# Twenty-four attention heads placed inside the levels of a delta rule's matrix inverse

### What does this kernel compute?

```python
    o_a = sparse_index_attention(q, k, v, q_idx, k_idx, w_idx).reshape(B, T, A_WIDTH)
    o_b = gated_deltanet(b_qkv, b_z, b_beta, b_a, conv_w, a_log, dt_bias, delta_norm_w)
    h = h + jnp.concatenate([o_a, o_b], axis=-1) @ w_out
    return h + moe_ffn(rms_norm(h, norm_ffn_w), w_router, b_router, w_gate_up, b_gate_up,
                       w_down, b_down)
# of sparse_index_attention, for 128 queries at a time (topk = 128):
        _, idx = lax.top_k(iscore, topk)
        p = jax.nn.softmax(jnp.concatenate([s_met, s_sel], axis=-1), axis=-1).astype(v.dtype)
# of chunk_gated_delta_rule:
    t_inv = lax.linalg.triangular_solve(a_mat + eye, jnp.broadcast_to(eye, a_mat.shape),
                                        left_side=True, lower=True, unit_diagonal=True)
```

### Which lines change?

The 24 heads of tiles 0 to 2 go into the first 24 levels. In level `at`, TensorE makes the scores of head `at`, VectorE masks them, ScalarE takes the exponential of head `at - 1`, TensorE transposes it, and head `at - 2` is multiplied with the values; each engine's step has its source in the level before. Scores use one PSUM bank and transposes and outputs another, and each head's output is copied out by ScalarE. Of the 48 top-k steps, 10 run where VectorE waits for the gates ahead of the delta rule, 2 in each level of the short chunk, and 8 in the levels of each long chunk (1, 2, 3, 1, 0, 1). The two copies of `feed` move from VectorE to ScalarE, but for chunk 0. Filler products (`keep_awake`) stay with the 8 heads of tile 3, the only ones left behind the delta rule.

```diff
+
+        EARLY = (NT - 1) * AH
+        STEPS_AT = {1: 1, 2: 2, 3: 3, 4: 1, 5: 0, 6: 1}
+        early_prob = [r3[:, 6720 + 400 * b:6720 + 400 * b + 400] for b in range(2)]
+        early_pT = [r3[:, 7520 + 512 * b:7520 + 512 * b + 512] for b in range(2)]
...
+            def feed(c):
+
+                n = chunk_len(c)
+                act_e.wait_ge(f_ps, c)
+                own(A(F_GB[0:n, :, :], gg[0:n, c, :].unsqueeze(2).to_broadcast([n, 4, P]), ACT.Copy))
+                A(F_RK[0:n, :, 0:n], rqk[0:n, c, 4:8].unsqueeze(2).to_broadcast([n, 4, n]), ACT.Copy).then_inc(f_in, 1)
+
...
+            def early_exp(q):
+
+                w, hh = META + P * (q // AH + 1), q % AH
+                act_e.wait_ge(a_msk, q + 1)
+                A(early_prob[q % 2][:, 0:w], early_prob[q % 2][:, 0:w], ACT.Exp, scale=-1.0, bias=qmax[:, hh:hh + 1],
+                  accum_out=qsums[q // AH % 2][:, hh:hh + 1]).then_inc(a_exp, 1)
+
+            def early_turned(q):
+
+                w = P * (q // AH + 1)
+                act_e.wait_ge(a_pT, q + 1)
+                A(early_pT[q % 2][:, 0:w], ps[4][:, 0:w], ACT.Copy).then_inc(a_pTc, 1)
+                A(early_pT[q % 2][0:META, 384:512], ps[4][0:META, 384:512], ACT.Copy).then_inc(a_pTc, 1)
+
+            def early_output(q):
+
+                j, hh = q // AH, q % AH
+                act_e.wait_ge(a_ops, q + 1)
+                A(oab[:, j, AD * hh:AD * hh + AD], ps[4][:, 0:AD], ACT.Copy).then_inc(a_oev, 1)
 
...
             decays(0)
             for c in range(5):
@@ -840,6 +873,14 @@
                     for g in range(2):
                         act_e.wait_ge(f_Yps, 2 * levels_before(c, lv) + g + 1)
                         A(F_Y[0:n, pair(g), 0:n], Y_bank(g, n), ACT.Copy).then_inc(f_Y, 1)
+                    at = levels_before(c, lv)
+                    if 0 <= at - 1 < EARLY:
+                        early_exp(at - 1)
+                    if 0 <= at - 2 < EARLY:
+                        early_turned(at - 2)
+                        early_output(at - 2)
+                    if c < 4 and lv == 2:
+                        feed(c + 1)
                     if c and lv == 3:
...
-            attn_exp(0)
-            for q in range(NT * AH):
+            attn_exp(EARLY)
+            for q in range(EARLY, NT * AH):
...
@@ -1166,6 +1207,9 @@
             own(V.tensor_tensor(st1, st4, st2, ALU.max), d_stat)
             dve.wait_ge(a_stat, 1)
             own(V.reciprocal(rqk[:, :, :], rqk[:, :, :]))
+            for steps in range(10):
+                top_k(steps)
+            steps = 10
             dve.wait_ge(a_stat, 2)
...
+            def early_mask(q):
+
+                j, hh = q // AH, q % AH
+                w = META + P * (j + 1)
+                dve.wait_ge(a_sc, q + 1)
+                own(V.tensor_tensor_reduce(early_prob[q % 2][:, 0:w], ps[3][:, 0:w], visible[j], -AD ** -0.5, 3.0e38,
+                                           ALU.add, ALU.min, qmax[:, hh:hh + 1]), a_msk, wait=False)
+
+            def early_normalize(j):
+
+                dve.wait_ge(a_oev, AH * (j + 1))
+                own(V.reciprocal(qinv, qsums[j % 2]))
+                o = oab[:, j, 0:AW].rearrange("p (a d) -> p a d", a=AH)
+                own(V.tensor_tensor(o, o, bc(qinv.unsqueeze(2), [P, AH, AD]), ALU.mult), a_on)
+
...
@@ -1293,13 +1356,14 @@
                     if lv != levels(c)[-1]:
                         dve.wait_ge(f_Dps, full_updates(c, lv) + 1)
                         own(V.tensor_tensor(F_D[0:n, :, 0:n], F_D[0:n, :, 0:n], bank(6, n)[:, :, 0:n], ALU.subtract), f_Dd, wait=False)
+                    at = levels_before(c, lv)
+                    if at < EARLY:
+                        early_mask(at)
 
                     if lv == 1:
                         head_rest(c)
                     if c and lv == 2:
                         residual(c - 1)
-                    if c < 4 and lv == 2:
-                        feed(c + 1)
                     if c and lv == 4:
                         new_state(c - 1)
                     if c < 4 and lv == (3 if c == 0 else 5):
@@ -1308,6 +1372,11 @@
                         outputs(c - 1)
                     if c < 4 and lv == levels(c)[-1]:
                         head_matrix(c + 1)
+                    for _ in range(2 if c == 0 else STEPS_AT[lv]):
+                        top_k(steps)
+                        steps += 1
+                    if at >= 10 and (at - 10) % AH == 0:
+                        early_normalize((at - 10) // AH)
                 if c < 4:
                     start_inverse(c + 1)
...
+            for q in range(EARLY, NT * AH):
+                j, hh = q // AH, q % AH
+                w = META + P * (j + 1)
+                dve.wait_ge(a_sc, q + 1)
+                own(V.tensor_tensor_reduce(prob[q % 3][:, 0:w], psum[:, 1024 * (q % 2):1024 * (q % 2) + w], visible[j], -AD ** -0.5, 3.0e38,
+                                           ALU.add, ALU.min, qmax[:, hh:hh + 1]), a_msk, wait=False)
+                if hh % 2:
+                    gated_norm(hh // 2)
...
+            def early_scores(q):
+
+                j, hh, rows = early_heads(q)
+                pe.wait_ge(a_msk, q)
+                M(ps[3][:, 0:META + P * (j + 1)], qT[rows, hh // 2, P * j:P * j + P], kT[rows, hh // 2, 0:META + P * (j + 1)],
+                  start=True, stop=True).then_inc(a_sc, 1)
+
+            def early_transposes(q):
+
+                j = q // AH
+                pe.wait_ge(a_exp, q + 1)
+                if q:
+                    pe.wait_ge(a_oev, q)
+                for b in range(j + 1):
+                    TR(ps[4][:, P * b:P * b + P], early_prob[q % 2][:, META + P * b:META + P * b + P], ident())
+                TR(ps[4][0:META, 384:512], early_prob[q % 2][:, 0:META], ident()).then_inc(a_pT, 1)
+
+            def early_outputs(q):
+
+                j, hh, _ = early_heads(q)
+                pe.wait_ge(a_pTc, 2 * q + 2)
+                o = ps[4][:, 0:AD]
+                for b in range(j + 1):
+                    M(o, early_pT[q % 2][:, P * b:P * b + P], vA[:, b, AD * hh:AD * hh + AD], start=(b == 0), stop=False)
+                M(o, early_pT[q % 2][0:META, 384:512], vM[:, AD * hh:AD * hh + AD], start=False, stop=True).then_inc(a_ops, 1)
...
@@ -1780,6 +1866,9 @@
                         for b in range(2):
                             i = M(Y_bank(g, n)[:, b, :], F_E[lv][0:n, 2 * g + b, 0:n], F_Dt[c % 2][0:n, 2 * g + b, 0:n], start=True, stop=True)
                         i.then_inc(f_Yps, 1)
+                    at = levels_before(c, lv)
+                    if at < EARLY:
+                        early_scores(at)
                     pe.wait_ge(f_Dd, full_updates(c, lv))
                     for g in range(2):
                         pe.wait_ge(f_Y, 2 * levels_before(c, lv) + g + 1)
@@ -1790,6 +1879,8 @@
                         for hh in range(BH):
                             i = M(ps[6][0:n, P * hh:P * hh + n], F_Y[0:n, hh, 0:n], F_D[0:n, hh, 0:n], start=True, stop=True)
                         i.then_inc(f_Dps, 1)
+                    if 0 <= at - 2 < EARLY:
+                        early_outputs(at - 2)
 
                     if c and lv == 2:
                         key_state(c - 1)
@@ -1801,6 +1892,8 @@
                         head_products(c + 1)
                     if c < 4 and last:
                         rest_products(c + 1)
+                    if 0 <= at - 1 < EARLY:
+                        early_transposes(at - 1)
             pe.wait_ge(f_Dt, transposed_updates(5) - 1)
             key_state(4)
             new_values(4)
@@ -1838,8 +1931,6 @@
             def attn_outputs(q):
                 j, hh = q // AH, q % AH
                 pe.wait_ge(a_pTc, 2 * q + 2)
-                if hh == 0 and j:
-                    pe.wait_ge(a_on, j)
                 o = ps[7][:, AD * hh:AD * hh + AD]
                 for b in range(j + 1):
                     M(o, pT[q % 2][:, P * b:P * b + P], vA[:, b, AD * hh:AD * hh + AD], start=(b == 0), stop=False)
@@ -1847,13 +1938,13 @@
                 if hh == AH - 1:
                     i.then_inc(a_o, 1)
 
-            attn_scores(0)
-            attn_scores(1)
-            for q in range(NT * AH):
+            attn_scores(EARLY)
+            attn_scores(EARLY + 1)
+            for q in range(EARLY, NT * AH):
                 if q + 2 < NT * AH:
                     attn_scores(q + 2)
                 attn_transposes(q)
-                if q:
+                if q > EARLY:
                     attn_outputs(q - 1)
             attn_outputs(NT * AH - 1)
 

...
-            attn_scores(0)
-            attn_scores(1)
-            for q in range(NT * AH):
+            attn_scores(EARLY)
+            attn_scores(EARLY + 1)
+            for q in range(EARLY, NT * AH):
                 if q + 2 < NT * AH:
                     attn_scores(q + 2)
                 attn_transposes(q)
-                if q:
+                if q > EARLY:
                     attn_outputs(q - 1)
```

(48 more changed lines are left out.)

### Where does the old version spend its time?

How to read it: one execution, slowest core, us unless ns; L and a number is a source line. 1 busy time by engine, 2 the same in 40 slices (tenths; PEclk the granted TensorE clock), 3 DMA queues, 4 the chain that set the end, 5 groups by cost and what they waited for, 6 DMA issues and landing times.

```text
span 1933.1 us, 27858 instructions
## 1 busy us (share of the span) xinstructions
PE 1796.7 (93%) x8343; PEld 1375.8 (71%) x8343; DVE 1441.9 (75%) x2029; ACT 1096.0 (57%) x1497; POOL 237.8 (12%) x289
## 2 busy tenths in 40 slices
PE   4999857777999899999999999999999999999996
PEld 4986726676564567777777777777777777777774
DVE  4556645667933568888888888888888878888886
ACT  4443241113332247677777767767767777776774
POOL 0000001220000101211211211211111121121121
PEclk8999957889999679999999999999999999999998
DMA  7102120000023179999999999999999999999998
GB/s 259 66 1 73 54 88 1 0 12 1 1 65 137 45 227 355 347 376 372 334 371 375 339 368 376 358 356 371 363 347 374 372 327 373 373 344 365 369 353 315
DMA packets 141391, 483.50 MB, mean 250 GB/s; under 512 B 19234, under 2 KB 20468, under 8 KB 141140
## 3 DMA queue, kind: packets, MB, share of 16 engines
q1 hardware_dynamic: 129328, 449.18, 61.4%
q0 software_dynamic: 11888, 33.72, 7.4%
q10 hardware_dynamic: 132, 0.03, 0.0%
HBM read 468.71 MB, written 26.21 MB: 256 GB/s over the span
## 4 chain that ended last, share of the span: by engine, by line
PE 79%; DVE 11%; DMA 5%; ACT 3%; issue 2%; SPq 1%; POOL 0%; DVEq 0%; ACTq 0%; POOLq 0%
PE psum L1966 15%; PE psum L1967 14%; PE psum L1968 14%; PE psum L1954 8%; DMA ring<-in_w_down 4%; PE psum L1876 3%; PE psum L1940 2%; DVE ring L1157 2%; PE psum L1973 1%; PE psum L1947 1%; PE psum L1607 1%; PE psum L1609 1%; PE psum L1608 1%; PE psum L1570 1%; DVE small L1156 1%
## 5 line engine op out<-in xcount | busy, mean ns | idle before, releaser
L1482 DVE TENSOR_TENSOR w_lo<-ring,w_hi 128x1024 fp32r<-128x1024 f32 x698 | 822.7, 1220 | 176.9 <-ACT w_hi L900 172.6
L900 ACT ACTIVATE w_hi<-ring 128x1024 fp32r<-128x1024 f32 x698 | 712.5, 1055 | 133.1 <-DMA ring<-in_w_down 61.3
L1966 PE MATMUL psum<-w_hi,xe_hi 128*128 128x512 f32 x924 | 390.6, 423 | 0.0
L1968 PE MATMUL psum<-w_hi,xe_lo 128*128 128x512 f32 x924 | 361.3, 391 | 0.0
L1967 PE MATMUL psum<-w_lo,xe_hi 128*128 128x512 f32 x924 | 360.4, 390 | 0.0
L1967 PEld LDWEIGHTS psum<-w_lo,xe_hi 128*128 128x128 f32 x924 | 173.8, 188 | 49.5 <-issue 16.1
L1966 PEld LDWEIGHTS psum<-w_hi,xe_hi 128*128 128x128 f32 x924 | 173.8, 188 | 49.4 <-issue 14.8
L1966 PE MATMUL psum<-w_hi,actT_hi 128*128 128x512 f32 x462 | 201.2, 435 | 0.1
L1968 PEld LDWEIGHTS psum<-w_hi,xe_lo 128*128 128x128 f32 x924 | 173.4, 188 | 37.6
L1967 PE MATMUL psum<-w_lo,actT_hi 128*128 128x512 f32 x462 | 183.4, 397 | 0.0
L1968 PE MATMUL psum<-w_hi,actT_lo 128*128 128x512 f32 x462 | 181.9, 394 | 0.0
(11 more groups left out here) (364 smaller groups left out, 2735.5 us busy)
## 6 DMA issues: line engine op xcount, KB each, us to landing
ring<-in_w_gate_up SPq DMA_DIRECT2D x540, 512.0 KB, 9.4
ring<-in_w_down SPq DMA_DIRECT2D x264, 512.0 KB, 9.9
ring<-in_w_in SPq DMA_DIRECT2D x6, 2048.0 KB, 16.8
ring<-in_w_out SPq DMA_DIRECT2D x2, 2048.0 KB, 15.4
acc<-h POOLq DMA_DIRECT2D x8, 512.0 KB, 5.1
ring<-in_x SPq DMA_DIRECT2D x4, 512.0 KB, 9.1
h<-in_x SPq DMA_DIRECT2D x4, 512.0 KB, 6.9
xs<-r POOLq DMA_DIRECT2D x4, 512.0 KB, 3.4
```

The lines of the kernel that those rows point to most:

```text
L900: A(w_hi[s % RING][:, :], raw_piece(n), ACT.Copy).then_inc(w_hi_ready, 1)
L1482: V.tensor_tensor(w_lo[s % RING][:, :], raw_piece(split_piece_number(s)), f32(w_hi[s % RING][:, :]), ALU.subtract)\
L1966: M(o, hi[:, kk], wh[:, c], start=False, stop=False)
L1968: ins = M(o, lo[:, kk], wh[:, c], start=False, stop=(k == 7))
```

### What were the times without the change?

| | us |
|---|---|
| measured time, median of 3 | 1936.52 (1936.11 to 1936.57) |
| the profiled execution: time, span | 1934.99, 1933.1 |
| first update in a level of the short chunk | from 287.74 |
| delta rule: a middle long chunk; last long chunk with the end of the state updates | 384.5 to 422.8; 422.8 to 463 |
| attention, heads of tiles 0 to 2 | 463 to 534 |
| attention, heads of tile 3 | 534 to 568 |
| the experts | from about 690 to the end |

### Did it help?

New time over old: 0.9845, so faster.

The changed kernel takes 1909.17 us (1906.98 to 1912.47, 4 runs), the kernel before beside it 1936.32 (1929.93 to 1936.57, 4 runs); the ratio is 0.9845, with a 95% interval of 0.9806 to 0.9884. The two profiled spans are 1933.1 and 1905.4 us, 27.7 apart.

A forecast was written before the change was run, and what follows sets the result against it. It took VectorE to bound the 71 us stretch and no engine to be full in a delta chunk. Saved: 71 - 38 = 33, less 3 overlooked, 30, giving 1906 us, with 1890 to 1924 to hold 8 times in 10.

The forecast's parts named there:

- VectorE bounds the stretch of 24 heads: From 463 to 534 us, VectorE was taken as the bound, busy 67.42 of 71.00 us with masks and top-k steps.
- The stretch of 71 us goes as a whole: Behind the delta rule, ahead of the output projection: the whole 71 us was to be removed and reach the end.
- A long chunk gets 6 to 8 us longer, 28 in all: Four long chunks of the delta rule: moved work only partly fits idle TensorE and VectorE time, adding 28 us.
- The short chunk 5: Short chunk of the delta rule: was to get 5 us longer.
- The gates 2 to 3: VectorE's 7.35 us wait for the gates: ten steps of about 1 us there were to add 2 to 3 us.
- Filling tile 3 anew 2 to 3: Attention of tile 3: filling its pipeline anew was to add 2 to 3 us.
- The clock may give 1 to 3 us a chunk: TensorE's granted clock of 0.89 in the chunk may rise with fuller work, worth 1 to 3 us; left as margin.
- The sum: Whole kernel: 71 us removed less 38 added saves 33, less 3 for what is overlooked, 30.
- the 3 us kept in hand: Whole kernel: 3 us taken off the 33 us saving for anything overlooked.
- The strongest way to a slower kernel: Longer chains of waits between three engines add 3 us in 24 levels; kernel about 1941 us; slower given 0.04.

### Why was the prediction right, and where it was off?

The forecast was 1906 us, with 1890 to 1924 as its range, and 1909.17 us were measured. Direction, size and range hold; the diagnosis of what bounded the kernel, and the two largest terms that were added, were off.

**What the kernel gained from, outright.** Behind the delta rule, the 24 heads of tiles 0 to 2 filled some 71 us in which VectorE (67.4 of 71.0 us busy) and TensorE (67.9) were full together; attention there is 70.7 us shorter without them. Inside the delta rule, all that work lengthens it by 43.4 us, from 176.3 to 219.7, and the gates ahead of it by 2.9. That is 24.4 us net. Behind the change 4.2 us more went, 3.0 of them in groups of the output projection that happened to get more of the full clock, and the experts gave 0.9 back: 27.7 us between the two profiled executions. Of the 27.3 us gained between the delta rule's start and the end of attention, 10.4 (10.1 in the delta rule, 0.3 in tile 3) are the price of the 24 filler products that the change drops: with them given back inside the levels those two stretches took 264.3 us against 253.9, and the kernel 1924.6. The other 16.9 are the overlap itself (281.2 against 264.3). The split is from one profiled execution of each kernel, and single stretches of one kernel differed by 5 us between executions.

**It takes both halves.** With the top-k steps spread over the levels but the heads left behind the delta rule, the kernel took 1956.4 us, 19 more than the kernel before beside it: up to the normalization of tile 2 the 24 heads still took 75.4 us, where they had taken 78.0, although VectorE was busy for only 16.0 of them, as TensorE was full (73.6), and the delta rule grew by 22.6. With the top-k steps in the levels left out and the heads there, the delta rule took 213.8. So steps alone add 22.6 us to the delta rule, heads alone 37.5, and both together 43.4: most of the steps lie beside the heads' products. It works both ways: with the transposes of the real keys and their products with the values left out of the heads, the delta rule took 222.1 and 216.7 us in two runs against 219.7 with all of them, and in one middle chunk 37.1 of 46.8 us of the chain of waits went through VectorE, where it had been 11.7 of 48.6.

**Step by step.**

- *VectorE bounds the stretch of 24 heads.* Half of the truth. It was read from VectorE's busy time of 67 in 71 us, while TensorE's 67.92 stood in the same row; the forecast took the 27.8 us of fillers off the work that moves, and not off the bound. With VectorE freed, the heads' time to the normalization of tile 2 fell by only 2.6 us. It did no harm here, since both engines' work moved.
- *The stretch of 71 us goes as a whole.* 70.7, right.
- *A long chunk gets 6 to 8 us longer, 28 in all.* They got 6.5, 9.6, 9.5 and 10.9 us longer, 36.5 in all. This is the largest miss. The forecast counted on TensorE's waits to take in part of the 31 to 40 us; but the chain of waits through a full level is TensorE alone, and the heads' products add up to 33.6 us on it in the four chunks, 2.1 us in a level of the third. The forecast had said so itself: it put 0.9 to 2 us of TensorE on every head and wrote that this is added in full levels, and six of them are 5 to 12 us a chunk. The first chunk, with the narrow heads of tile 0, was in the range; those with wider ones weren't.
- *The short chunk 5.* It was 6.9. There the levels are light (before, some 2 us), and two steps of 1 us in each can't hide: with the steps left out of the levels, it grew by 2.7.
- *The gates 2 to 3.* 2.9 up to the start of the delta rule, of which 2.2 at the wait itself: ten steps of 0.99 us in a wait of 7.35. Right.
- *Filling tile 3 anew 2 to 3.* About 1: 34.2 us for tile 3 alone, against 33.0 from the last top-k step to the end of attention before.
- *The clock may give 1 to 3 us a chunk.* It gave nothing: 0.81, 0.91, 0.88 and 0.94 in the long chunks before, and 0.81, 0.89, 0.93 and 0.93 after.
- *The sum.* 71 less 38 was to be 33; 70.7 less 46.3 was 24.4. The forecast took 3 us off for what might be overlooked and came to 30; stages behind the change gave 3.3, mostly by chance of the clock, and the measured total came to 27. The near hit is in part luck: the delta rule and the gates were 10.8 us over the forecast (46.3 in place of 35.5), and most of that was made up by attention (2.2), by the 3 us kept in hand and by the stages behind (3.3).

The strongest way to a slower kernel, a chain of waits adding 3 us in each of 24 levels, didn't come: over 27 levels the delta rule grew by 43.4 us, 1.6 a level.

### What carries over to other kernels?

Where two engines are both busy for 95% of a stretch, each is the bound, and moving the work of one alone gains little: spreading the top-k steps took 56 us from VectorE and 2.6 from the stretch. Before work is moved, price its filler products as well: what keeps TensorE's clock up in one stage may be dropped in another. For the heads inside the levels that was worth 10 of the 27 us; for the same heads behind the delta rule, dropping it cost 26. And in a level that is one chain through TensorE, count added products one for one (33.6 of 36.5 us), while steps on another engine beside it are nearly free, here 38 steps for some 6 us. They are free only as long as that chain is the longer one: without the heads in the levels, the delta rule grew by 22.6 us with the same steps.

### What did the runs show of the hardware?

**The clock of a chunk is partly chance.** Near the end of every long chunk TensorE waits for VectorE, and its granted clock falls to 0.50 there. It comes back about at the start of the next chunk (at 458 us in the changed kernel, ahead of long chunk 4) or some way into it. How far differs: in two runs of one kernel, the one with fewer products for its heads, the first level of chunk 2 ran its eight products of `Y` in 2.05 us in one (at 362.6 us), and in 1.13 at full clock in the other, and the half clock lasted to about 427 us in chunk 3 of one, to 469 us in chunk 4 of the other. A chunk costs some 5 us more then (52.0 against 46.9 us), which is as much as the spread of the changed kernel's four runs (1906.98 to 1912.47). A single profile is no ground for a difference of 5 us in this kernel. Over a whole execution it can be more: the kernel before took 1931.31 to 1953.34 us in 13 executions on one occasion, the four from 1947.77 up with a mean granted clock of 0.940 or 0.941 and the others with 0.947 to 0.951. The Trainium skill ("TensorE: Matmul & The Clock Gate", section "Part 1: The HAM clock gate (the "warmup" mystery)") says that "the default state is throttled, and activity releases the throttle"; the traces agree in that the 24 heads had a granted clock of 0.50 without their fillers and 0.96 with them. The busy share doesn't tell of it: at 0.50, TensorE was still busy for 89.9 of 91.7 us.

**A VectorE operation of 0.69 us took 1.57.** The first operation of each long chunk's inverse reads two operands of SBUF. In the kernel before it started just before GpSimd did (418.91 and 418.95 us) and took 0.69 us; the next one took 1.64 beside GpSimd. After the change a top-k step stands ahead of it, GpSimd is already at work from 453.54 us, and the same operation takes 1.57; the top-k step beside GpSimd isn't slower than elsewhere. That the order does it is shown: with the top-k steps left out of the levels, all four took 0.69 us again, one of them at 452.50 us with GpSimd from 452.54. It costs little here: the step and the slower operation fill the time that TensorE needs anyway, and from 453.47 us to the first operation of long chunk 4 that waits for TensorE (459.08) it is 5.6 us, where it had been 4.8 (418.89 to 423.67). Timeline of VectorE, then of GpSimd, in the changed kernel:

```profile
453.49 0.69 DVE L1197 MAX8 small<-ring 128x8 f32<-128x512 f32 x1
454.22 0.09 DVE L1198 MATCH_VALUE_LOAD ring<-small,ring 128x8 f32 x1
454.30 0.68 DVE L1198 MATCH_REPLACE8 ring<-small,ring 128x512 f32<-128x512 f32 x1
455.01 1.57 DVE L1263 TENSOR_TENSOR ring<-ring,kc 128x512 f32<-128x512 f32 x1
456.61 1.65 DVE L1264 TENSOR_TENSOR ring<-kc,ring 128x512 f32<-128x512 f32 x1
```

```profile
453.54 8.30 POOL L527 TENSOR_TENSOR ring<-ring,kc 128x512 f32<-128x512 f32 x6 [40.45 <-DVE small L1258]
```

The Trainium skill ("SBUF — State Buffer", section "SBUF: two separate sides") has VectorE operations with two SBUF inputs and GpSimd's share one port pair, which whoever starts first holds for the whole instruction. The traces agree in which operations slow down and in the order of their starts; no run here took GpSimd away to prove the port.
